# Quarter loads with semaphores of their own, operand sums by adding transfers, one low split from GpSimd to VectorE

## The chip, the cores and the metric

One NeuronCore of a Trainium2 chip runs the whole program. The metric is the device time of one execution in microseconds. Four compute engines matter: TensorE (PE, the matrix products), VectorE (DVE), ScalarE (ACT) and GpSimd (POOL). SyncE (SP) issues the loads from memory.

## What is computed

The program runs two blocks over 512 tokens of width 1024, in float32. The first is an attention block; the second has two layers, each with a mixer and this gated feed-forward part, where D_FF is 2816:

```python
def gated_conv_ffn(x, w_gate, w_up, conv_w, conv_b, w_down):
    g = jnp.einsum('bsd,df->bsf', x, w_gate)
    g = causal_dwconv3(g, conv_w) + conv_b
    up = jnp.einsum('bsd,df->bsf', x, w_up)
    return jnp.einsum('bsf,fd->bsd', jax.nn.silu(g) * up, w_down)
```

The change touches the gate and up products of this part and nothing else. It is run twice, once for each layer.

## The kernel before

**Split operands.** Each float32 operand of a product is used as two float32r pieces, high and low. ACT copies the value into the high piece, then DVE or POOL subtracts the high piece from the value into the low piece. A product runs three passes: high by high, high by low, low by high. So each weight tile costs one ACT copy (`w_hi`, `act_seventh`), one subtraction (`w_lo`, `seventh_low`) and 3 matmuls for each 128 rows of depth.

**The 22 tiles of D_FF.** The first four (`PLAIN = 4`) are *plain*: each has a gate unit and an up unit, eight units of 24 matmuls with 512 columns. For each tile there follows the convolution (`tap` on ACT, `taps` on DVE), silu (ACT), a scaling by the norm (`scaled`, POOL), the product with up (`plain_hidden`, DVE) and the split of the result (`plain_hi`, `plain_low`). While they run, the operands of the later tiles are prepared: `dve_x_token` writes the normalised tokens `x_tok`, `pool_x` forms four sums of its parts (`x_sum`, T1N to T4), and `act_x` and `dve_x` split seven operands into `XS`.

**The pairs.** The other 18 tiles use seven half-size products p1 to p7 in place of eight for a tile's gate and up together. A product is 12 matmuls of 256 columns. `SEVEN` gives their order in a turn: p1, p4, p3, p2, p6, p5, p7; p4 and p3 belong to the pair of the turn before (`OF_LAST`). Each uses a quarter of the weights, 128 x 512: u1, u2 of up, g1, g2 of gate, or a sum. The sums are `e = u1 + u2` (`first_sum`, POOL, for p5), `u1 += g1` (`third_sum`, a transfer that adds, for p7), `g1 += e` (`second_sum`, POOL, for p6) and `g2 += g1` (`fourth_sum`, a transfer that adds, for p3). POOL issues both kinds of transfer.

**What orders the work.** Every engine has its own queue, written out by hand, and semaphores tie them together. One turn of the pair loop is `period(i, fs)` on each engine: PE in `periods` of `pe_ffn`; ACT splits weights three products ahead (`hi_ahead`), once the product four back has freed the slot; DVE follows with `lo_ahead`, except for the positions in `POOL_LO = (5, 6)`, which are p5 and p7 and are split low by POOL. The turn of POOL is `first_sum` and `third_sum` of the next pair, `fourth_sum` of this one, the low splits of p5 and p7, then `second_sum` of the next pair. `load_pair` on SP loads the quarters of a pair in the order u1, g1, u2, g2, into buffers that alternate from pair to pair: u1 waits for the low split of p7 of the pair two back, g1 for its `fourth_sum`, u2 for the low split of p4 of the pair before and g2 for that of p3. All four count on one semaphore, and `loaded` waits for all four:

```python
def loaded(eng, layer, i, gs):
    eng.wait_ge(sem(f"pair_load{gs % 2}"), num(64 * (N_PAIR // 2 * layer + (gs - PLAIN) // 2 + 1), i, 128))
```

`first_sum` waits for it, and so does ACT for the high splits of p1, p2 and p4.

Lines to follow: L2506 the quarter loads, L2559 the matmuls of the pairs, L2614 the high and L2620 the low split of a quarter, L2799 `first_sum`, L2804 `third_sum`, L2811 `second_sum`, L2816 `fourth_sum`, L2661 `pool_x`, L2636 `act_x`, L2644 and L2646 `dve_x`, L2651 the tokens, L393 and L397 the plain unit with its low pass last, L410 the other plain units, L351 and L367 the high and low split of a plain unit, L2857 the taps, L2792 `scaled`, L2908 the sum that p4 waits for.

## Time and profile before

| | |
|---|---|
| median of 3 runs | 1818.08 us (1818.07 to 1819.58) |
| the profiled execution | 1823.57 us, its span 1821.9 us |
| PE busy | 1719.3 us (94%) |
| DVE busy | 1126.7 us (62%) |
| ACT busy | 892.1 us (49%) |
| POOL busy | 649.6 us (36%) |
| mean TensorE clock granted | 0.987 |

The span is what the profiler saw between the first and the last instruction; the execution's own time lies 1.7 us above. Busy shares are means over the whole program, in which the feed-forward products of the two layers are two stretches: about 862 to 1145 us and 1410 to 1690 us. All times below are microseconds from the start of the span, unless marked ns.

### The profile page before, as it was taken

Reading aid. Unit: us, or ns where it says so; the run is one execution under the profiler, and the core shown is the slowest. Engines: PE = TensorE matmul, PEld = TensorE weight load, DVE = VectorE, ACT = ScalarE, POOL = GpSimd, SP = SyncE. Lnnn points to the kernel's source line nnn. Section 1 sums busy time; section 2 is a strip of 40 time slices with the busy share of each in tenths; the row PEclk is TensorE's granted clock in tenths of the full one; section 3 lists DMA queues with packets and bytes.
Section 4 is the critical chain, followed back from the end, with each engine's and each line's share of the span. In section 5 each row is a group of like instructions: output and inputs, shape, how many; then the busy total and the mean of one; then the engine's idle time right before and its main releaser. Section 6 shows DMA issues by size and latency. Waiting matters only on the chain.

```text
span 1821.9 us, 29445 instructions
## 1 busy us (share of the span) xinstructions
PE 1719.3 (94%) x9907; PEld 1494.8 (82%) x9907; DVE 1126.7 (62%) x1967; ACT 892.1 (49%) x1677; POOL 649.6 (36%) x733
## 2 busy tenths in 40 slices
PE   7999999999999999999878889999999888889998
PEld 6788789999878888888678888888887678888887
DVE  6677767777743345754777777433355777877332
ACT  6676766666632233333355555323454455555222
POOL 3555666565410001001355665010013355665000
PEclk9999999999999999999999999999999999999999
DMA  4111123323233342233345554432332345554332
GB/s 132 50 50 54 50 59 83 83 70 82 70 92 92 92 144 76 70 98 94 92 103 135 125 129 111 136 99 88 93 93 81 92 100 128 138 130 108 107 95 87
DMA packets 294704, 173.58 MB, mean 95 GB/s; under 512 B 13807, under 2 KB 279922, under 8 KB 294610
## 3 DMA queue, kind: packets, MB, share of 16 engines
q1 hardware_dynamic: 281714, 148.69, 28.4%
q0 software_dynamic: 12704, 23.34, 7.3%
q8 instruction: 54, 0.88, 0.2%
q10 hardware_dynamic: 192, 0.33, 0.1%
q14 instruction: 40, 0.33, 0.1%
HBM read 147.02 MB, written 2.16 MB: 82 GB/s over the span
## 4 chain that ended last, share of the span: by engine, by line
PE 61%; DVE 16%; issue 8%; POOL 6%; ACT 5%; DMA 4%; DVEq 0%; ACTq 0%; POOLq 0%
PE ps L410 37%; PE ps L2559 8%; PE ps L1026 3%; DVE w_split L2620 3%; PE ps L3023 2%; DVE w_split L367 2%; PE ps L876 2%; DMA w_raw_b<-in_w_ffn_gate_dram 2%; DMA w_raw<-in_w_ffn_gate_dram 2%; POOL e_sum L2799 1%; POOL w_split L2620 1%; DVE tmp L1369 1%; PE ps L889 1%; DVE arena_r L1374 1%; PE ps L855 1%
## 5 line engine op out<-in xcount | busy, mean ns | idle before, releaser
L410 PE MATMUL ps<-arena_r,w_split 128*128 128x512 f32 x2094 | 486.3, 393 | 15.7 <-DVE w_split L367 13.9
L410 PEld LDWEIGHTS ps<-arena_r,w_split 128*128 128x128 f32 x2094 | 394.8, 189 | 104.4 <-DVE w_split L367 17.2
L410 PE MATMUL ps<-u,w_split 128*128 128x512 f32 x1641 | 400.0, 395 | 0.0
L367 DVE TENSOR_TENSOR w_split<-w_raw,w_split 128x1024 fp32r<-128x1024 f32 x149 | 188.9, 1268 | 297.1 <-ACT w_split L351 297.0
L351 ACT CAST w_split<-w_raw 128x1024 fp32r<-128x1024 f32 (+4 forms) x249 | 213.2, 874 | 300.4 <-PE ps L410 264.8
L410 PEld LDWEIGHTS ps<-u,w_split 128*128 128x128 f32 x1641 | 304.0, 188 | 62.9 <-issue 0.5
L2559 PE MATMUL ps<-xs_u,w_split 128*128 128x256 f32 x1728 | 235.8, 291 | 55.8 <-POOL w_split L2620 47.5
L2559 PEld LDWEIGHTS ps<-xs_u,w_split 128*128 128x128 f32 x1728 | 219.1, 195 | 65.3 <-DVE tmp L2915 31.6
L1977 POOL TENSOR_TENSOR tmp<-tmp 128x512 f32<-128x512 f32 x33 | 46.7, 1416 | 261.1 <-ACT tmp L1933 232.4
L365 POOL TENSOR_TENSOR w_split<-w_raw,w_split 128x256 fp32r<-128x256 f32 x168 | 123.0, 763 | 23.7 <-ACT w_split L351 23.7
L1974 POOL COPY tmp<-tmp 128x512 f32<-128x512 f32 x5 | 3.2, 649 | 349.0 <-ACT tmp L1933 183.4
L2559 PE MATMUL ps<-xs_b,w_split 128*128 128x256 f32 x864 | 119.8, 290 | 3.1 <-DVE ps L2908 3.1
L2559 PEld LDWEIGHTS ps<-xs_b,w_split 128*128 128x128 f32 x864 | 111.7, 196 | 4.0 <-DVE w_split L2620 3.6
L2620 DVE TENSOR_TENSOR w_split<-w_raw_b,w_split 128x512 fp32r<-128x512 f32 x90 | 105.1, 1169 | 13.3 <-ACT w_split L2614 12.1
L1026 PE MATMUL ps<-u,w_split 128*128 128x264 f32 x768 | 105.8, 287 | 2.1 <-DVE arena_r L1394 1.8
L1097 ACT ACTIVATE tmp<-ps,stats 128x144 f32<-128x144 f32 (+3 forms) x128 | 69.4, 542 | 76.7 <-DVE stats L1361 74.5
L2620 DVE TENSOR_TENSOR w_split<-w_raw,w_split 128x512 fp32r<-128x512 f32 x90 | 97.4, 1083 | 13.3 <-ACT w_split L2614 12.0
L1026 PEld LDWEIGHTS ps<-u,w_split 128*128 128x128 f32 x768 | 98.6, 188 | 4.7 <-DVE arena_r L1394 2.7
L1595 POOL TENSOR_TENSOR tmp<-tmp,ones 128x48 f32<-128x48 f32 x128 | 44.9, 351 | 152.8 <-DVE tmp L1369 152.7
L2614 ACT CAST w_split<-w_raw 128x512 fp32r<-128x512 f32 x108 | 67.1, 621 | 46.5 <-PE ps L2559 41.5
L2614 ACT CAST w_split<-w_raw_b 128x512 fp32r<-128x512 f32 x108 | 66.9, 621 | 45.7 <-PE ps L2559 33.9
L1361 DVE CUSTOM_DVE_ANT_0 ps<-ps,tmp 128x144 f32<-128x144 f32 (+3 forms) x128 | 65.6, 513 | 23.6 <-issue 22.0
(335 smaller groups left out, 2675.0 us busy)
## 6 DMA issues: line engine op xcount, KB each, us to landing
w_raw<-in_w_in_dram SPq DMA_DIRECT2D x118, 256.0 KB, 3.1
w_raw<-in_w_ffn_down_dram SPq DMA_DIRECT2D x64, 256.0 KB, 3.0
w_raw<-in_w_ffn_gate_dram SPq DMA_DIRECT2D x52, 256.0 KB, 3.2
w_raw<-in_w_ffn_up_dram SPq DMA_DIRECT2D x52, 256.0 KB, 3.2
w_raw_b<-in_w_ffn_up_dram SPq DMA_DIRECT2D x36, 256.0 KB, 3.2
w_raw_b<-in_w_ffn_gate_dram SPq DMA_DIRECT2D x36, 256.0 KB, 3.2
w_raw_b<-w_raw_b POOLq DMA_DIRECT2D x36, 256.0 KB, 4.3
w_raw<-w_raw POOLq DMA_DIRECT2D x36, 256.0 KB, 3.7
```

Of the source, the lines that this page charges most:

```text
L351: ins = act.copy(dst, src)
L365: ins = eng.tensor_tensor(lo[:, at_:at_ + n], r[:, at_:at_ + n], hi[:, at_:at_ + n], ALU.subtract)
L367: ins = eng.tensor_tensor(lo, r, hi, ALU.subtract)
L410: last = pe.matmul(out_ap, w_tile(c, ws, k - n0), moving(k, ms), start=start and n == 0, stop=stop and n == len(total) - 1, skip_group_che ...
L1026: ins = pe.matmul(bank(b, 0, HALF), w_tile(c + j, ws, k), u[:, k, ms, half * HALF:(half + 1) * HALF], start=k == 0 and n == 0, stop=k == K ...
L1097: act.activation(probs(b), scored(b), ACT.Exp, bias=neg[:, b:b + 1], scale=-1.0, accum_out=rs[:, b:b + 1]) \
L1361: dve.tensor_tensor_reduce(out=scored(b), in0=scored(b), in1=mask, scale=1.0, scalar=3.0e38, op0=ALU.add, op1=ALU.min, accum_out=neg[:, b: ...
L1595: pool.tensor_tensor(dst, repeated(prob[:, b % 2, 0:META], 3), repeated(ones[:, 0:META], 3), ALU.mult) \
L1977: ins = pool.tensor_tensor(acc[:, 0, :], acc[:, 0, :], sq[:, n % 2, :], ALU.add)
L2559: ins = pe.matmul(out_, split_slot(layer, fs, pos, ws)[:, kk * P:(kk + 1) * P], XS[kind][:, kk, ms, :], start=kind in ("p1", "p2", "p5") a ...
L2614: act.copy(split_slot(layer, fs, pos, HI), quarter(layer, gs, WEIGHT_OF[kind])).then_inc(sem("s_hi"), 1)
L2620: eng.tensor_tensor(split_slot(layer, fs, pos, LO), src, split_slot(layer, fs, pos, HI), ALU.subtract) \
```

## The change

Four things are altered, all in the feed-forward part.

1. The single count of quarter loads becomes four kinds: `up_load` for u1 and u2, `g1_load`, `g2_load` (each for even and odd pairs). `first_sum` waits for the two up quarters, `third_sum` for g1 as well, and ACT for the quarter that it reads.
2. `POOL_LO` is `(6,)`: the low split of p5 moves from POOL to DVE, at its place in `lo_ahead`.
3. `pool_x` (four additions on POOL) is replaced: ACT writes the first term of each sum into `x_sum` (`act_x_begin`, four copies of 128 x 1024, with a sign), and five transfers issued by POOL add the rest (`pool_x_add`). T4 is now built from T1N by two transfers, where it was T2 minus a part.
4. The plain stage is written in another order. All units from the third on run their low pass last (they wait for the high split, and for the low one only before the last 8 matmuls); before, only the third did. Convolution and hidden values of plain tiles go to two PSUM banks (`plain_conv`) and no longer to `cnv` and `hid`.

```diff
-POOL_LO = (5, 6)
+POOL_LO = (6,)
+LOADS = {"u1": "up", "u2": "up", "g1": "g1", "g2": "g2"}
...
-        def loaded(eng, layer, i, gs):
-            eng.wait_ge(sem(f"pair_load{gs % 2}"), num(64 * (N_PAIR // 2 * layer + (gs - PLAIN) // 2 + 1), i, 128))
+        def loaded(eng, layer, i, gs, part):
+
+            per = 32 if part == "up" else 16
+            eng.wait_ge(sem(f"{part}_load{gs % 2}"), num(per * (N_PAIR // 2 * layer + (gs - PLAIN) // 2 + 1), i, 2 * per))
...
-                if not (isinstance(i, int) and gs < PLAIN + 2):
+                if isinstance(i, int) and gs < PLAIN + 2:
+                    pe.wait_ge(sem("ffn_a_lo"), FT * layer + gs - 1)
+                else:
                     pe.wait_ge(sem("ffn_a_done"), per_tile(layer, i, gs, 2))
...
+                if j >= 2:
+                    pe.wait_ge(sem("w_hi"), c0 + j + 1)
+                    product_low_last(pe, bank(j % 4), c0 + j, moving, range(KT), True, lambda: w_ready(pe, c0 + j), True) \
+                        .then_inc(sem("w_used"), 1)
+                    continue
...
+        def act_x_begin(act, layer, m):
+
+            act.wait_ge(sem("x_dve"), X_STEPS * layer + KT)
+            dst, first, sign = ((T1N, B12, -1.0), (T4, B21, -1.0), (T2, B22, 1.0), (T3, B12, -1.0))[m]
+            act.activation(dst, first, ACT.Copy, scale=sign).then_inc(sem("x_hi"), 1)
...
+        def pool_x_add(pool, layer, m):
+
+            begun = (X_BEGUN + len(X_ORDER)) * layer
+            pool.wait_ge(sem("x_hi"), begun + (1, 2, 3, 2, 4)[m])
+            if m == 2:
+                pool.wait_ge(sem("x_sum"), 48 * layer + 16)
+            elif m == 3:
+                pool.wait_ge(sem("x_sum"), 48 * layer + 16)
+                pool.wait_ge(sem("x_fourth"), 32 * layer + 16)
+            elif m == 4:
+                pool.wait_ge(sem("x_sum"), 48 * layer + 32)
+            dst, term = ((T1N, B11), (T4, B22), (T2, T1N), (T4, T1N), (T3, B22))[m]
+            pool.dma_start(dst, term, accum_op=ALU.add).then_inc(sem("x_fourth" if m in (1, 3) else "x_sum"), 16)
...
             def first_sum(i, gs):
-                loaded(pool, layer, i, gs)
+                loaded(pool, layer, i, gs, "up")
...
             def third_sum(i, gs):
+                loaded(pool, layer, i, gs, "g1")
                 pool.wait_ge(sem("summed_w"), summed_to(layer, i, gs, 1))
...
             scaled(0)
-            pool_x(pool, layer, 0)
-            pool_x(pool, layer, 1)
+            pool_x_add(pool, layer, 0)
+            pool_x_add(pool, layer, 1)
             scaled(1)
-            pool_x(pool, layer, 2)
-            pool_x(pool, layer, 3)
+            first_sum(0, PLAIN)
+            pool_x_add(pool, layer, 2)
+            pool_x_add(pool, layer, 3)
+            third_sum(0, PLAIN)
+            pool_x_add(pool, layer, 4)
             scaled(2)
-            first_sum(0, PLAIN)
-            third_sum(0, PLAIN)
             second_sum(0, PLAIN)
             scaled(3)
...
             plain_gate(0)
             w_lo(dve, c0 + 2)
+            taps(0, 0, plain_conv(0))
             dve_x_token(dve, layer, range(0, 4))
-            taps(0, 0, cnv[:, 0, :])
+            w_lo(dve, c0 + 3)
             dve_x_token(dve, layer, range(4, KT))
-            w_lo(dve, c0 + 3)
             plain_hidden(0)
```

**POOL, one turn of the pair loop.** Before (`w_raw` and `w_raw_b` hold the quarters of odd and even pairs, `e_sum` the sum e, `w_split` the split weights):

```order
L2799 TENSOR_TENSOR e_sum<-w_raw_b 128x512
L2804 DMA w_raw_b<-w_raw_b 128x512
L2816 DMA w_raw<-w_raw 128x512
L2620 TENSOR_TENSOR w_split<-e_sum,w_split 128x512
L2620 TENSOR_TENSOR w_split<-w_raw,w_split 128x512
L2811 TENSOR_TENSOR w_raw_b<-w_raw_b,e_sum 128x512
```

Now:

```order
L2827 TENSOR_TENSOR e_sum<-w_raw_b 128x512
L2833 DMA w_raw_b<-w_raw_b 128x512
L2845 DMA w_raw<-w_raw 128x512
L2624 TENSOR_TENSOR w_split<-w_raw,w_split 128x512
L2840 TENSOR_TENSOR w_raw_b<-w_raw_b,e_sum 128x512
```

The first of the two low splits (p5, out of `e_sum`) has left the queue; the rest keeps its order.

**DVE, the same turn, from one p4 sum to the next.** Before:

```order
L2908 TENSOR_TENSOR ps<-ps,up_right 128x256
L2620 TENSOR_TENSOR w_split<-w_raw,w_split 128x512 x2
L2921 TENSOR_TENSOR tmp<-ps,tmp 128x256
L2857 SCALAR_TENSOR_TENSOR ps<-tmp,vec,ps 128x512 x2
L2915 TENSOR_TENSOR tmp<-ps,tmp 128x256
L2620 TENSOR_TENSOR w_split<-w_raw_b,w_split 128x512
L2620 TENSOR_TENSOR w_split<-w_raw,w_split 128x512
L2927 SCALAR_TENSOR_TENSOR ps<-ps,tmp 128x512
L2620 TENSOR_TENSOR w_split<-w_raw,w_split 128x512
```

Now:

```order
L2938 TENSOR_TENSOR ps<-ps,up_right 128x256
L2624 TENSOR_TENSOR w_split<-w_raw,w_split 128x512 x2
L2624 TENSOR_TENSOR w_split<-e_sum,w_split 128x512
L2951 TENSOR_TENSOR tmp<-ps,tmp 128x256
L2887 SCALAR_TENSOR_TENSOR ps<-tmp,vec,ps 128x512 x2
L2945 TENSOR_TENSOR tmp<-ps,tmp 128x256
L2624 TENSOR_TENSOR w_split<-w_raw_b,w_split 128x512
L2624 TENSOR_TENSOR w_split<-w_raw,w_split 128x512
L2957 SCALAR_TENSOR_TENSOR ps<-ps,tmp 128x512
L2624 TENSOR_TENSOR w_split<-w_raw,w_split 128x512
```

The split of p5 stands between the splits for p2 and p6 and the sum of the gate's right half (L2951), on which the taps wait.

**POOL, the plain stage.** Before:

```order
L2792 TENSOR_TENSOR tmp<-tmp 128x512
L2661 TENSOR_TENSOR x_sum<-x_tok 128x1024
L2661 TENSOR_TENSOR x_sum<-x_sum,x_tok 128x1024
L2792 TENSOR_TENSOR tmp<-tmp 128x512
L2661 TENSOR_TENSOR x_sum<-x_tok 128x1024
L2661 TENSOR_TENSOR x_sum<-x_sum,x_tok 128x1024
L2792 TENSOR_TENSOR tmp<-tmp 128x512
L2799 TENSOR_TENSOR e_sum<-w_raw_b 128x512
L2804 DMA w_raw_b<-w_raw_b 128x512
L2811 TENSOR_TENSOR w_raw_b<-w_raw_b,e_sum 128x512
```

Now:

```order
L2820 TENSOR_TENSOR tmp<-tmp 128x512
L2679 DMA x_sum<-x_tok 128x4x256 x2
L2820 TENSOR_TENSOR tmp<-tmp 128x512
L2827 TENSOR_TENSOR e_sum<-w_raw_b 128x512
L2679 DMA x_sum<-x_sum 128x1024 x2
L2833 DMA w_raw_b<-w_raw_b 128x512
L2679 DMA x_sum<-x_tok 128x4x256
L2820 TENSOR_TENSOR tmp<-tmp 128x512
L2840 TENSOR_TENSOR w_raw_b<-w_raw_b,e_sum 128x512
```

Four additions have become five transfers of 512 KB. The last of them stands ahead of the third `scaled`, and waits for the third transfer to land.

## Rows read from the trace of the kernel before

**Rows 1.** The page's first line.

```profile
span 1821.9 us, 29445 instructions
```

**Rows 2.** By stretch: us, busy PE, PEld, DVE, ACT, POOL, clock, DMA share, GB/s.

```profile
1043.62:1114.95 71.33, 62.61 (x505) 61.05 (x505) 57.02 (x73) 41.48 (x79) 43.67 (x37) 1.00 0.56 133
...
884.92:932.01 47.09, 35.88 (x156) 28.69 (x157) 38.83 (x35) 22.16 (x31) 27.17 (x16) 0.93 0.36 91
1429.30:1476.38 47.08, 34.81 (x156) 27.83 (x157) 38.82 (x35) 22.24 (x31) 27.09 (x16) 0.95 0.36 90
```

**Rows 3.** Who waited for whom, 1043.62 to 1114.95: total, times, longest.

```profile
PE ps L2559 <- POOL w_split L2620: 10.3, 7, 1.6
...
DVE ps L2857 <- ACT ps L2727: 5.6, 6, 1.1
```

**Rows 4.** Timeline of one turn: start, duration, engine, line, operation, [idle before].

```profile
1054.57 2.58 DVE L2620 TENSOR_TENSOR w_split<-w_raw,w_split 128x512 fp32r<-128x512 f32 x1
...
1055.48 1.70 PE L2559 MATMUL ps<-xs_u,w_split 128*128 128x256 f32 x12 [1.46 <-POOL w_split L2620]
...
1057.96 0.37 SPq L2506 DMA_DIRECT2D w_raw_b<-in_w_ffn_up_dram  x1
1058.27 1.18 DVE L2620 TENSOR_TENSOR w_split<-w_raw_b,w_split 128x512 fp32r<-128x512 f32 x1
...
1059.47 0.37 SPq L2506 DMA_DIRECT2D w_raw_b<-in_w_ffn_gate_dram  x1
...
1062.56 1.29 POOL L2799 TENSOR_TENSOR e_sum<-w_raw_b 128x512 f32<-128x512 f32 x1 [3.67 <-DMA w_raw_b<-in_w_ffn_gate_dram]
1062.88 3.02 PE L2559 MATMUL ps<-xs_u,w_split 128*128 128x256 f32 x24
...
1064.75 1.20 POOL L2816 DMA_DIRECT2D w_raw<-w_raw  x1
1065.32 1.92 POOL L2620 TENSOR_TENSOR w_split<-e_sum,w_split 128x512 fp32r<-128x512 f32 x1
...
1066.56 1.93 POOL L2620 TENSOR_TENSOR w_split<-w_raw,w_split 128x512 fp32r<-128x512 f32 x1
1067.37 1.69 PE L2559 MATMUL ps<-xs_u,w_split 128*128 128x256 f32 x12 [1.47 <-POOL w_split L2620]
```

**Rows 5.** Line L2620 on DVE: duration in ns, min/median/max.

```profile
L2620 DVE TENSOR_TENSOR w_split<-w_raw_b,w_split x90: 676/693/3867, 921.4 to 1674.4; 128x512 fp32r<-128x512 f32 x90
```

**Rows 6.** Timeline of PE: plain units, then products of pairs 4 and 20.

```profile
888.82 13.93 PE L410 MATMUL ps<-arena_r,w_split 128*128 128x512 f32 x48 [3.91 <-DVE w_split L367]
...
916.65 5.74 PE L410 MATMUL ps<-arena_r,w_split 128*128 128x512 f32 x24 [1.16 <-DVE w_split L367]
...
922.23 1.59 PE L2559 MATMUL ps<-xs_u,w_split 128*128 128x256 f32 x12
...
932.01 1.70 PE L2559 MATMUL ps<-xs_u,w_split 128*128 128x256 f32 x12 [1.24 <-POOL w_split L2620]
...
1127.07 1.70 PE L2559 MATMUL ps<-xs_u,w_split 128*128 128x256 f32 x12 [1.60 <-POOL w_split L2620]
...
1476.38 2.93 PE L2559 MATMUL ps<-xs_u,w_split 128*128 128x256 f32 x12 [1.16 <-POOL w_split L2620]
...
1671.55 1.70 PE L2559 MATMUL ps<-xs_u,w_split 128*128 128x256 f32 x12 [0.61 <-POOL w_split L2620]
```

**Rows 7.** Timeline 884 to 905: units split, last tokens, third operand sum.

```profile
884.64 1.03 ACT L351 CAST w_split<-w_raw 128x1024 fp32r<-128x1024 f32 x1
...
887.55 1.21 DVE L367 TENSOR_TENSOR w_split<-w_raw,w_split 128x1024 fp32r<-128x1024 f32 x1
...
899.57 3.38 POOL L2661 TENSOR_TENSOR x_sum<-x_tok 128x1024 f32<-128x1024 f32 x1
```

**Rows 8.** DMA issues of the page: KB each, median us to landing.

```profile
big<-in_x_dram SPq DMA_DIRECT2D x4, 512.0 KB, 5.4
```

**Rows 9.** Line L2816 (`fourth_sum`, 256 KB each): from issue to landing.

```profile
DMA to landing us min/median/max: 3.3/4.3/4.8
```

More of the change, by code:

```diff
@@ L247, in hybrid_blocks_kernel @@
         cnv, at = view(tmp, at, 2, SEQ)
-        hid, at = view(tmp, at, 1, SEQ)
+        at += SEQ
         rbc_ffn, at = view(tmp, at, 1, SEQ)
@@ L2506, in load_pair @@
                 sp.dma_start(quarter(layer, gs, name).rearrange("p (k n) -> p k n", k=4), src) \
[L2507 removed]
+                    .then_inc(sem(f"{LOADS[name]}_load{gs % 2}"), 16)
         def load_ffn(sp, layer):
@@ L2601, in act_seventh @@
             if kind in ("p1", "p2", "p4"):
-                loaded(act, layer, i, gs)
+                loaded(act, layer, i, gs, LOADS[WEIGHT_OF[kind]])
             else:
@@ L2672, in tap @@
                 if f > 1:
-                    act.wait_ge(sem("ffn_a_done"), FT * layer + f - 1)
-                act.activation(cnv[:, f % 2, :], gpad[:, f % 2, 0:SEQ], ACT.Copy, scale=ffn_vec(layer, 0, f)) \
+                    act.wait_ge(sem("ffn_a_lo"), FT * layer + f - 1)
+                act.activation(plain_conv(f), gpad[:, f % 2, 0:SEQ], ACT.Copy, scale=ffn_vec(layer, 0, f)) \
                     .then_inc(sem("ffn_tap"), 1)
@@ L2678, in silu @@
                 act.wait_ge(sem("ffn_conv"), 2 * FT * layer + 2 * f + 2)
-                act.activation(cnv[:, f % 2, :], cnv[:, f % 2, :], ACT.Silu, bias=ffn_vec(layer, 3, f)).then_inc(sem("ffn_silu"), 1)
+                act.activation(cnv[:, f % 2, :], plain_conv(f), ACT.Silu, bias=ffn_vec(layer, 3, f)) \
+                    .then_inc(sem("ffn_silu"), 1)
             def plain_hi(f):
                 act.wait_ge(sem("ffn_a_done"), FT * layer + f + 1)
-                act.copy(a_r[:, f, HI, :], hid[:, 0, :]).then_inc(sem("ffn_a_hi"), 1)
+                act.copy(a_r[:, f, HI, :], plain_conv(f)).then_inc(sem("ffn_a_hi"), 1)
             def plain_unit(j):
@@ L2713, in act_ffn @@
             silu(3)
+            act_x(act, layer, "p4")
             act_seventh(act, layer, 0, *ORDER[2])
```

90 lines of the change are left out of this document (42 added, 48 removed).

## The prediction

> **What bounds the kernel now.** I read the busy times by stretch first, to see where PE is not full. Over six turns of the pair loop PE is busy 62.61 of 71.33 us, and over the plain stage of either layer 35.88 or 34.81 of 47.1 us [rows 2]. The first is 8.7 us lost in six turns, the second 11 to 12 us lost once in each layer. Both stretches are what the change rewrites.
>
> Next, the table of waits says who ends PE's idle time in the loop: 10.3 us in six turns, behind POOL's low split L2620, never more than 1.6 us at once [rows 3]. That is one stop per turn. The timeline of a turn says which [rows 4]: the 24 matmuls of p2 and p6 end at 65.90 (1062.88 + 3.02), and the next product, p5, starts at 1067.37, 0.13 us after the end of the first of two low splits on POOL (1065.32 + 1.92). p5 is one of the two products that POOL splits.
>
> Why is POOL late each time? Follow the same rows backwards. The split stands behind `fourth_sum` and `third_sum`, behind `first_sum` at 1062.56, which waited 3.67 us for a load; that load is g2, issued at 1059.47, because DVE's split of p3 ended at 59.45 (1058.27 + 1.18). That split's buffer came free when the p5 that began at 1055.48 had run. So the turn closes on itself: p5, high split, low split of p3, load of g2, `first_sum`, the queue of POOL, p5. It takes 1067.37 - 1055.48 = **11.89 us**, of which PE works all but 1.47. PE's own turn is therefore 10.42 us.
>
> Over all, the first p5 of a layer to the one 16 turns later takes 1127.07 - 932.01 = 195.06 and 1671.55 - 1476.38 = 195.17 us [rows 6]: 12.20 us a turn. The 0.3 us above 11.89 are the longer first turn and turns in which PE runs at the lower clock: the first p5 of layer 1 takes 2.93 us in place of 1.70 [rows 6].
>
> **The change part by part.** The sum is made against the profiled execution, 1823.57 us; its span is 1821.9 [rows 1]. The median of the runs is 5.5 us below that, so I take 5.5 off at the end.
>
> *The loop, p5 on DVE.* This cuts the circle where it bites: p5 needs DVE's split, whose inputs (`e`, made a turn before) are long there. POOL's queue is shorter by one split, 1.24 us (1066.56 - 1065.32). p7, still on POOL, runs 1.5 us after p5 and has that much more time. *The separate semaphores* let `first_sum` start when u2 has landed: issued at 1057.96 against 1059.47, so 1.5 us earlier. Both act on the same circle; neither costs an instruction on PE. What is late next has three candidates.
>
> (a) PE itself: 10.42 us.
>
> (b) A circle of loads: `fourth_sum` is issued 2.19 us after `first_sum` begins (1064.75 - 1062.56), lands 4.3 us later [rows 9], then g1 and u2 are issued, about 0.5 us, and the next `first_sum` follows 3.1 us after its load's issue (1062.56 - 1059.47). Sum 10.1 us; 9.1 with the shortest landing.
>
> (c) DVE. It is busy 57.02 / 6 = 9.50 us a turn [rows 2], but not by its own work: a low split takes 0.69 us when nothing is in its way [rows 5], and 2.58 and 1.18 us beside POOL's [rows 4]. Both excesses, 1.89 and 0.49, make 2.4 us a turn. Without them DVE's turn is 7.1, and with the moved split 7.8. Then there is a wait for ACT ahead of the taps, 5.6 / 6 = 0.93 [rows 3]; together 8.7 before any blocking. POOL goes from four operations with SBUF inputs to three, and no two splits stand back to back any more. If the blocking is between half of the old and all of it, 1.2 to 2.4, DVE's turn is 9.9 to 11.1.
>
> All three lie near 10.4, and DVE's queue is in fixed order, so not every turn will fit: I take the middle between 10.42 and 11.1, **10.8 us**. Gain: 32 turns x (12.20 - 10.8) = **45 us**. Bounds: 10.42 gives 57, and 11.6 (turns 0.3 better than 11.89) gives 19.
>
> A rule speaks against the moved split. The DVE split of 2.58 us ended at 1057.15; POOL's second split ends at 1068.49, so in the turn before at about 1056.60 [rows 4]. 0.55 us later DVE was done, nearly its own 0.69 [rows 5]: it had been blocked, and then ran. The Trainium skill says the same (SBUF — State Buffer, Who interferes with whom): a DVE instruction with two SBUF inputs and a GpSimd one that reads SBUF exclude each other, whole instruction by whole instruction. By it the moved split is one more that can be caught; the price is the rival below.
>
> *The plain stage.* PE stops 3.91 us before the fourth unit, whose low split DVE runs at 887.55, after all tokens [rows 6, 7]. Now its high split stands before silu (it was at 884.64, behind it), its low split behind four tokens only, at about 884 to 885, and its first 16 matmuls need the high piece alone. That stop goes: 3.9 us. The later plain units had their low splits behind DVE splits of operands that POOL's additions blocked; POOL's additions take 3.38 us each [rows 7], two pairs of them, and are gone. I walked the new order with these durations (plain unit 5.74, copy of 1024 columns 1.03, DVE split 1.21 [rows 6, 7]): the eight units end at about 913.5, where the first pair product now starts at 922.23 [rows 6]. Two units took 13.93 us behind the stop, and not 2 x 5.74, with the granted clock at 0.93 of full in this stretch [rows 2, 6], that is partly at 1.2 in place of 2.4 GHz; without the stop the clock may stay up, which the walk takes for granted.
>
> But the pair's first products need the operand sums. The transfers add 512 KB each; no row shows such a one. Bounds: 4.3, as the adding transfer of half the size [rows 9], and 8.6, twice it; a plain load of 512 KB takes 5.4 [rows 8]. I take 5.5, nearest to that row. T1N starts when ACT's first copy is done, about 889, and lands by 895. T2 stands behind `first_sum` on POOL (quarters landed, about 899.5; issued 901.5), lands at 907; T3 waits for it, is issued by 908.5 and lands at 913 to 914. Behind T3 stand `scaled` of the third tile and with it DVE's `plain_hidden`, `plain_gate` and the split for the first pair product: p1 at about 914. p2 stands behind T3's copy and split on ACT and DVE: about 918 to 919. p6 follows at 921, p5 at 922.5, against 932.01. Less 1 us for slips: **8 us** a layer, 16 in all. Bounds: with the walk's stops gone, 11; with transfers of 8.6 us, three in series add 6 of which T1N's is hidden, so 8 - 5 = 3.
>
> By the Trainium skill (DMA: Bandwidth & Descriptors, Anatomy of one DMA) a transfer issued by GpSimd would take 2.0 us plus its bytes at 436 GB/s, an estimate of 3.2 us for these. It gives 2.6 for the 256 KB ones, where the row has 4.3, so the row decides; by the rule the plain stage would gain 2 us more a layer.
>
> *ACT* gets four copies of 1.03 us in a stretch where it is busy 22.16 of 47.09 us [rows 2]; they cost nothing while no high split waits behind them. Two stand ahead of the splits of units 5 and 7, which have over 2 us to spare in the walk. *PSUM* for the plain convolution changes neither count nor size, and takes one SBUF input from DVE's subtraction, so nothing.
>
> Sum: 45 + 16 = **61 us**. 1823.6 - 61 = 1762.6, less 5.5: **1757 us**.
>
> **The rivals.** A measurement of this kernel can tell about 0.2%, 3.6 us, from no change.
>
> 1. *DVE becomes the bound.* The moved split is caught as often as the others: 1.2 us on average (0.69 plus its share of the blocking), so 9.50 + 1.2 + 0.93 = 11.6 us a turn. Gain 32 x 0.6 = 19 plus 16: about **1783**. For it: five splits a turn become six, one of them straight after the moment when `first_sum` starts. Against it: POOL has one operation less. Chance 0.22.
> 2. *The operand sums come late.* Each transfer 8.6 us or more, POOL's queue held behind the third: plain stage gains 3 or nothing, the loop as forecast: 1818 - 45 - 3 = **1770**. Chance 0.10.
> 3. *Slower.* Each of POOL's three operations catches a DVE split from its first moment: 1.3 + 1.9 + 1.9 = 5.1 us (`first_sum` and a split of rows 4, `second_sum` taken as long as a split), so 7.8 + 5.1 + 0.93 = 13.8 us a turn, and 32 x 1.6 = 51 us lost against 16 won: **1853**. It decides from a DVE turn of 12.7 on (12.2 + 16/32). Against it: POOL's four operations a turn now cost DVE 2.4 us, not 7. Chance 0.06.
> 4. *Nothing gained in the loop*, since p7 remains on POOL and waits in p5's place. POOL's split of p7 ended 68.49 - 67.24 = 1.25 us after that of p5, about when p7 is due; with 1.24 less in front and 1.5 earlier loads this is unlikely, and would still leave the plain stage. With that one lost too, 1818. Chance 0.04.
>
> **How the numbers follow.** Forecast 0.58, rivals 0.22, 0.10, 0.06, 0.04. Faster by over 0.2%: the first three, 0.90; within: 0.04; slower: 0.06. The range takes in the best bounds, 57 + 22 = 79 (1739), and the first two rivals with 11.6 us a turn and a plain stage of 3 a layer, 19 + 6 = 25 (1793): 1739 to 1794.
>
> **What would show it.** In the pair loop the wait of PE behind POOL's low split should fall from 1.5 us a turn to nearly nothing, and p5 should repeat every 10.4 to 11.1 us. DVE's busy share there should rise from 80% to about 90%, and POOL's `first_sum` should wait for an up load, not a gate load. In the plain stage PE should run units 3 and 4 without a stop, and the first pair product should start some 8 us earlier after the layer's first unit. I am wrong if PE now waits for DVE (its p4 sum, L2908 before, or its splits) more than 0.5 us a turn, or if PE's stop has only moved to p7 or to the first pair products.

## The result and the profile after

The changed kernel takes **1806.25 us** (median of 3 runs, 1806.0 to 1807.41) against 1818.08 us: a ratio of 0.9934, with a 95% interval of 0.9911 to 0.9956. It is 12 us faster, where 61 us were forecast; 1757 us and the range of 1739 to 1794 us are both missed. The direction is right.

The page of the changed kernel, first line and the busy times, for [rows 1]:

```profile
span 1804.6 us, 29513 instructions
...
PE 1704.6 (94%) x9907; PEld 1485.9 (82%) x9907; DVE 1102.2 (61%) x2003; ACT 896.7 (50%) x1685; POOL 582.4 (32%) x699
```

**Where the difference lies.** Each layer can be cut at instructions that both kernels have: the norm's product (L1984, now L1985, the one beside the first plain unit), the first p3 of the pair loop, and the first product of the down projection. From norm to p3 (the plain stage and the first, longer turn of the pairs) the layers took 66.66 and 67.32 us before and take 66.52 and 66.52 now. From p3 to the down projection (17 turns) they took 204.84 and 204.30 and take 200.07 and 196.17. So the loop gives 12.9 us and the plain stage 0.9. The other 3.5 us between the two profiles lie ahead of the first feed-forward part, where nothing was changed; the medians differ by 11.8 us.

The 12.9 us are no even gain. Counted from p3 to p3, the median of the first sixteen turns was 11.93 us in layer 0 and 11.91 in layer 1, and is 11.88 and 11.57 now: the usual turn of layer 0 has hardly changed. But four turns of the kernel before took 15.73, 14.00, 13.54 and 13.58 us, and the longest one now takes 12.33. In each of the four PE stopped 1.8 to 2.8 us for POOL's split of p5 and then ran at the lower clock (granted over the 5 us from 994: 0.50 of full):

```profile
994.32 2.92 PE L2559 MATMUL ps<-xs_u,w_split 128*128 128x256 f32 x12 [2.77 <-POOL w_split L2620]
```

Less the shorter turns right behind them, these four make up some 7 of the 12.9 us. That is read from one profiled execution of each kernel.

By stretch: four turns of the loop, the plain stage from its third unit to the first pair product, and the first products of the pairs. The columns are those of [rows 2].

```profile
1039.97:1087.48 47.51, 41.43 (x336) 40.56 (x337) 37.22 (x53) 27.36 (x53) 22.61 (x20) 1.00 0.58 133
881.35:916.67 35.32, 27.36 (x122) 22.37 (x120) 24.16 (x28) 16.80 (x21) 12.03 (x10) 0.92 0.89 186
916.67:932.00 15.33, 10.56 (x51) 10.00 (x52) 11.29 (x13) 8.37 (x15) 8.06 (x7) 0.64 0.30 64
```

Four turns take 47.51 us, 11.88 a turn, and DVE is busy for 78% of them, POOL for 48%. No engine is full, and yet such a turn lasts as long as the one of [rows 4].

**The loop.** Who waited for whom, 1039.97 to 1111, as [rows 3]:

```profile
POOL e_sum L2827 <- DMA w_raw<-in_w_ffn_up_dram: 10.7, 3, 3.6
...
PE ps L2564 <- DVE ps L2957: 9.9, 7, 1.6
```

The wait behind POOL's split is gone, and one of the same size stands at another product: PE waits for L2957 on DVE, which is `hidden`, the product of silu and up. The product that waits is p1 of the next pair. It writes the PSUM bank that the pair two back used, and `hidden` reads that bank last. The timeline of one turn shows on what `hidden` hangs:

```profile
1063.72 1.68 PE L2564 MATMUL ps<-xs_u,w_split 128*128 128x256 f32 x12 [1.49 <-DVE ps L2957]
...
1065.44 0.37 ACT L2749 COPY tmp<-ps 128x256 f32<-128x256 f32 x1 [0.28 <-PE ps L2564]
1065.70 0.62 ACT L2618 CAST w_split<-w_raw_b 128x512 fp32r<-128x512 f32 x1
1066.13 1.29 POOL L2827 TENSOR_TENSOR e_sum<-w_raw 128x512 f32<-128x512 f32 x1 [3.62 <-DMA w_raw<-in_w_ffn_up_dram]
1066.36 1.60 DVE L2624 TENSOR_TENSOR w_split<-w_raw_b,w_split 128x512 fp32r<-128x512 f32 x1 [0.48 <-ACT w_split L2618]
...
1066.75 1.59 PE L2564 MATMUL ps<-xs_t,w_split 128*128 128x256 f32 x12
...
1067.89 0.68 DVE L2963 TENSOR_TENSOR arena_r<-ps,arena_r 128x512 f32 x1
...
1068.49 0.68 DVE L2624 TENSOR_TENSOR w_split<-e_sum,w_split 128x512 fp32r<-128x512 f32 x1
...
1069.09 0.41 DVE L2951 TENSOR_TENSOR tmp<-ps,tmp 128x256 f32<-128x256 f32 x1
...
1069.63 0.69 ACT L2755 ACTIVATE ps<-tmp,vec 128x512 f32<-128x512 f32 x1 [0.64 <-DVE tmp L2951]
...
1070.47 1.66 DVE L2887 SCALAR_TENSOR_TENSOR ps<-tmp,vec,ps 128x512 f32<-128x512 f32 x2 [0.97 <-ACT ps L2755]
...
1072.26 0.69 ACT L2760 ACTIVATE tmp<-ps,vec 128x512 f32<-128x512 f32 x1 [0.65 <-DVE ps L2887]
...
1073.13 1.27 POOL L2840 TENSOR_TENSOR w_raw<-w_raw,e_sum 128x512 f32<-128x512 f32 x1 [2.08 <-DVE w_split L2624]
...
1073.49 1.47 DVE L2624 TENSOR_TENSOR w_split<-w_raw_b,w_split 128x512 fp32r<-128x512 f32 x1 [0.44 <-ACT w_split L2618]
```

Read it as one chain (times without their leading 10: 65.40 is 1065.40). p1 ends at 65.40; ACT copies its result and splits the next weight high; DVE splits it low, in 1.60 us in place of 0.69, beside `first_sum`; then, with no idle time between them, `hidden_low`, the **moved split of p5** (68.49) and the gate's right half (69.09); then tap on ACT, taps on DVE, silu on ACT, which ends at 72.95. DVE now runs another low split, 1.47 us beside `second_sum`, and only then `hidden`:

```profile
1074.88 0.69 DVE L2957 SCALAR_TENSOR_TENSOR ps<-ps,tmp 128x512 f32<-128x512 f32 x1
1075.62 1.57 PE L2564 MATMUL ps<-xs_u,w_split 128*128 128x256 f32 x11 [1.56 <-DVE ps L2957]
```

p1 to p1: 1075.62 - 1063.72 = **11.90 us**, a circle that closes on itself. Four of its steps on DVE are in it by their place in the queue alone, since `hidden` needs nothing of them: the split beside `first_sum`, `hidden_low`, the moved split, and the split beside `second_sum`. The moved one takes 0.68 us; the two blocked ones take 0.91 and 0.78 more than their own 0.69.

The first three do not cost their sum. The gate's right half needs the product p3 as well, which PE runs behind p1 and p4 and ends at 68.34 (1066.75 + 1.59). DVE comes to it at 69.09. So the three together delay it by 0.75 us, and that takes two of them at once: without the blocking, or without the moved split, DVE would come to it at about 68.4 (an estimate from these durations), when p3 has just ended. At the other end of the chain the split beside `second_sum` holds `hidden` for 1.93 us after silu (74.88 - 72.95).

**The plain stage.** PE's timeline, from the last low pass of the eight units, as [rows 6]:

```profile
906.74 1.98 PE L398 MATMUL ps<-arena_r,w_split 128*128 128x512 f32 x8
916.67 2.90 PE L2564 MATMUL ps<-xs_u,w_split 128*128 128x256 f32 x12 [7.96 <-DVE arena_r L2901]
920.82 2.93 PE L2564 MATMUL ps<-xs_u,w_split 128*128 128x256 f32 x12 [1.26 <-DVE w_split L2624]
927.26 4.60 PE L2564 MATMUL ps<-xs_u,w_split 128*128 128x256 f32 x24 [3.51 <-ACT tmp L2749]
```

The units run back to back, 5.44 us each, and end at 908.72, which is 39.3 us after the norm's product (869.46); before it was 49.5 us (922.39 - 872.86). These 10 us are all given back: PE stops for 7.96, 1.26 and 3.51 us, two products take 2.9 us in place of 1.6 at a clock of 0.64, and the 24 matmuls behind them 4.60 us in place of 3.02. The timeline of POOL and DVE and the transfers' landing tell why:

```profile
902.10 2.07 POOL L2827 TENSOR_TENSOR e_sum<-w_raw_b 128x512 f32<-128x512 f32 x1 [10.05 <-DMA w_raw_b<-in_w_ffn_up_dram]
904.12 1.77 POOL L2679 DMA_DIRECT2D x_sum<-x_sum  x2
...
909.78 1.28 POOL L2679 DMA_DIRECT2D x_sum<-x_tok  x1 [3.02 <-DMA x_sum<-x_sum]
910.35 3.10 DVE L2657 SCALAR_TENSOR_TENSOR xs_u<-x_sum,xs_u 128x1024 fp32r<-128x1024 f32 x1 [7.33 <-ACT xs_u L2643]
910.56 1.79 POOL L2820 TENSOR_TENSOR tmp<-tmp 128x512 f32<-128x512 f32 x1
...
DMA to landing us min/median/max: 5.1/6.8/10.0
```

`first_sum` waits 10.05 us for an up quarter, T2 stands behind it and goes out at 904.12, T3 waits for T2, and the third `scaled`, on which the hidden value of the third tile and p1 hang, stands behind T3. DVE's own queue holds that value a little longer still: ahead of it stands the low split of T2, which waited 7.33 us and then took 3.10 beside the third `scaled` (to 913.45, where `scaled` ended at 912.35). The DMA engines are busy for 0.89 of the stretch from 881.35 to 916.67.

### The profile page after: what moved, and what is told of

It reads as the page before. It is cut to its first block, busy times and chain, and to the rows that moved or that the text cites. A ratio compares the mean times of both kernels' runs of the same rounds, so it can differ in the third digit from the quotient of the medians.

```text
span 1804.6 us, 29513 instructions
## 1 busy us (share of the span) xinstructions
PE 1704.6 (94%) x9907; PEld 1485.9 (82%) x9907; DVE 1102.2 (61%) x2003; ACT 896.7 (50%) x1685; POOL 582.4 (32%) x699
## 4 chain that ended last, share of the span: by engine, by line
PE 62%; DVE 15%; issue 11%; ACT 7%; POOL 2%; DMA 1%; DVEq 0%; ACTq 0%; POOLq 0%
PE ps L411 37%; PE ps L2564 9%; PE ps L1027 3%; DVE ps L2887 3%; PE ps L3053 2%; ACT w_split L2618 2%; PE ps L877 2%; DVE ps L2957 1%; DVE tmp L1370 1%; DVE w_split L2624 1%; DVE arena_r L1375 1%; PE ps L890 1%; ACT ps L2755 1%; PE ps L856 1%; ACT tmp L1098 1%
## 5 line engine op out<-in xcount | busy, mean ns | idle before, releaser
L411 PE MATMUL ps<-arena_r,w_split 128*128 128x512 f32 x1854 | 425.2, 390 | 1.8 <-POOL w_split L366 1.5
L411 PEld LDWEIGHTS ps<-arena_r,w_split 128*128 128x128 f32 x1854 | 347.2, 188 | 77.0 <-POOL w_split L366 1.9
L368 DVE TENSOR_TENSOR w_split<-w_raw,w_split 128x1024 fp32r<-128x1024 f32 x149 | 179.1, 1202 | 298.3 <-ACT w_split L352 298.1
L2564 PE MATMUL ps<-xs_u,w_split 128*128 128x256 f32 x1728 | 230.1, 291 | 68.4 <-DVE ps L2957 43.0
L2564 PE MATMUL ps<-xs_b,w_split 128*128 128x256 f32 x864 | 116.1, 284 | 2.0 <-DVE ps L2938 2.0
L2564 PEld LDWEIGHTS ps<-xs_b,w_split 128*128 128x128 f32 x864 | 107.6, 189 | 3.0 <-DVE w_split L2624 2.4
L2624 DVE TENSOR_TENSOR w_split<-w_raw_b,w_split 128x512 fp32r<-128x512 f32 x90 | 86.1, 956 | 19.7 <-ACT w_split L2618 18.3
L2624 DVE TENSOR_TENSOR w_split<-w_raw,w_split 128x512 fp32r<-128x512 f32 x90 | 82.0, 911 | 19.5 <-ACT w_split L2618 17.8
L2887 DVE SCALAR_TENSOR_TENSOR ps<-tmp,vec,ps 128x512 f32<-128x512 f32 x88 | 66.4, 755 | 38.1 <-ACT ps L2755 33.9
```

Of the source, the lines that this page charges most:

```text
L368: ins = eng.tensor_tensor(lo, r, hi, ALU.subtract)
L411: last = pe.matmul(out_ap, w_tile(c, ws, k - n0), moving(k, ms), start=start and n == 0, stop=stop and n == len(total) - 1, skip_group_che ...
L2564: ins = pe.matmul(out_, split_slot(layer, fs, pos, ws)[:, kk * P:(kk + 1) * P], XS[kind][:, kk, ms, :], start=kind in ("p1", "p2", "p5") a ...
L2624: eng.tensor_tensor(split_slot(layer, fs, pos, LO), src, split_slot(layer, fs, pos, HI), ALU.subtract) \
L2887: dve.scalar_tensor_tensor(out=c, in0=gpad[:, gs % 2, tap:tap + SEQ], scalar=ffn_vec(layer, tap, at_tile(dve, i, gs)), in1=c, op0=ALU.mult ...
```

## The experiments

All kernels compute the whole function. The ratios are against runs of the kernel before that were made together with each experiment (medians of 1817.51 to 1818.91 us). Two questions: what holds the loop at 11.9 us a turn, and what ate the plain stage's 10 us. In the diffs, position 4 of a turn is the place at which the splits of the next p1 are made, 5 and 6 those of the next p4 and p3, and 2 that of p5. H is the account of the chain through `hidden`.

### One part alone, put into the kernel before

```diff
-POOL_LO = (5, 6)
+POOL_LO = (6,)
```

> The kernel before with one line changed: POOL_LO = (6,), so that DVE splits p5. Theory H (a circle through the hidden values: p1 of a pair reuses the PSUM bank of the pair two back and waits for DVE's product hidden, which stands behind the end of p3, the gate's right half, tap, taps, silu; the moved split stands in that chain, ahead of the gate's right half): PE's wait moves from POOL's split of p5 to DVE's hidden ahead of p1, a turn takes 11.5 to 11.9 us, time 1808 to 1818. Rival L (the loads set the turn, since first_sum still waits for g2): PE waits for POOL's split of p7, turn 11.3 to 11.9, 1800 to 1815. The two differ in what PE waits for.

Measured: 1809.71 us (1808.26 to 1812.27), 0.9951 of before, 0.9935 to 0.9967.

The loads alone:

```diff
+LOADS = {"u1": "up", "u2": "up", "g1": "g1", "g2": "g2"}
...
             def first_sum(i, gs):
-                loaded(pool, layer, i, gs)
+                loaded(pool, layer, i, gs, "up")
...
             def third_sum(i, gs):
+                loaded(pool, layer, i, gs, "g1")
```

> The kernel before with the loads' semaphores of their own alone; POOL still splits p5 and p7. Theory H: first_sum starts 1.5 us earlier, POOL's split of p5 is in time, and the chain to hidden is shorter by the 0.7 us that the moved split adds in the changed kernel: turn 11.0 to 11.4 us, 34 turns, 1792 to 1806; faster than the changed kernel's loop. Rival: POOL's two splits one behind the other still block a DVE split for 1.9 us, which lands on the same chain: turn 11.6 or more, 1808 to 1816.

Measured: **1796.98 us** (1794.73 to 1800.87), 0.9873 (0.9856 to 0.9889).

Both edits together:

> Both loop edits (own semaphores, p5 split on DVE) in the kernel before; plain stage and operand sums untouched. Both theories: the loop runs as in the changed kernel, 11.5 to 11.9 us a turn with PE waiting ahead of p1 for hidden. If the plain stage of the changed kernel gives nothing, as its trace says (1.25 us later in layer 0, 0.8 earlier in layer 1, from the norm's product to the second p1), this runs at 1804 to 1808, as the changed kernel; if the plain stage had gained as forecast, 1820.

Measured: 1809.28 us (1807.74 to 1812.69), 0.9950 (0.9933 to 0.9967), 1.3 us above the edge of what was expected if the plain stage gives nothing.

PE's waits from 1000 to 1100 us (some nine turns), with the split alone:

```profile
PE ps L2559 <- DVE ps L2908: 5.0, 9, 0.7
PE ps L2559 <- POOL w_split L2620: 3.3, 9, 0.5
PE ps L2559 <- DVE ps L2927: 0.2, 1, 0.2
```

With the loads alone:

```profile
PE ps L2562 <- POOL w_split L2623: 6.2, 7, 1.0
PE ps L2562 <- DVE ps L2931: 1.1, 1, 1.1
```

With both:

```profile
PE ps L2562 <- DVE ps L2931: 13.1, 9, 1.8
```

What follows, against 1818.91 us: the loads' semaphores are worth 22 us by themselves, and the moved split 9. Together they are worth 10, within the intervals no more than the split alone. On top of the loads, the moved split **costs** 12 us. The wait for `hidden` (L2927 before, L2931 here) that I expected with the split alone was a miss: there p4's sum and POOL's split of p7 hold PE. It comes with both. And since the kernel with both has neither the transfers nor the new plain order and takes nearly the time of the changed kernel, these two are together worth little.

Why it takes both is read from the timelines. With the split alone `first_sum` starts late and, in the turn shown, blocks no split of DVE ahead of p3's end; the moved split is done before p3, and the gate's right half follows p3 at once:

```profile
1064.97 1.59 PE L2559 MATMUL ps<-xs_t,w_split 128*128 128x256 f32 x12
...
1066.67 0.43 DVE L2921 TENSOR_TENSOR tmp<-ps,tmp 128x256 f32<-128x256 f32 x1
```

That is 0.11 us after p3's end (1066.56), where the changed kernel took 0.75. The earlier loads make `first_sum` early, it then blocks the split ahead of the moved one, and only so does the moved one reach into the chain.

### The moved split taken back out

```diff
-POOL_LO = (6,)
+POOL_LO = (5, 6)
```

> The changed kernel with POOL_LO = (5, 6) again: POOL splits p5 and p7. Against the run with the loads' semaphores alone (1797.0) it differs in the plain stage and operand sums only. Theory H: the loop is that run's, 11.2 to 11.3 us a turn; plain stage nets nothing, so 1793 to 1801. Rival: moving the split to DVE was needed once the plain stage is rewritten, 1806 or more.

Measured: 1794.46 us (1793.63 to 1794.84), 0.9867 (0.9851 to 0.9884), as expected: 12 us faster than the changed kernel, the same 12 as between the two kernels above.

### Hidden ahead of the low split of p4

```diff
                     lo_ahead(i, fs, 4)
-                    lo_ahead(i, fs, 5)
                 if carried:
                     hidden(i, fs - 1)
                 if begun:
+                    lo_ahead(i, fs, 5)
                     lo_ahead(i, fs, 6)
```

> The changed kernel with DVE's product hidden ahead of the low split of p4 instead of behind it, nothing else. Theory H: hidden starts when silu is done, some 1.9 us earlier, p1 no longer stops (7 of 7 turns did, 1.5 us each), and the turn goes to 10.4 to 10.9 us: 34 turns x 1.0 = 25 to 40 us off 1806, so 1766 to 1781. Rival 1 (DVE has too much to do, 78% busy plus fixed order): the wait only moves to p4 or p3, turn above 11.3, 1797 or more. Rival 2 (circle of loads): PE then waits for POOL's split of p7, 1790 to 1800.

Measured: 1790.87 us (1788.81 to 1793.43), 0.9845 (0.9828 to 0.9861). Its waits of PE, 1000 to 1100 us:

```profile
PE ps L2564 <- DVE ps L2938: 6.9, 9, 1.0
PE ps L2564 <- POOL w_split L2624: 0.6, 1, 0.6
```

The wait for `hidden` is gone and 15 us with it, so the chain was the bound. A turn is now some 11.2 us and not 10.4 or 10.9: PE waits for p4's sum (L2938) instead, 0.8 us a turn, as rival 1 had it. The time is 10 us above the upper edge of what H gave.

The same move where the split of p5 is still POOL's, on top of the loads alone:

> The kernel before with the loads' semaphores of their own and DVE's hidden ahead of the low split of p4; POOL still splits p5. In the run with the semaphores alone PE waited 0.9 us a turn for POOL's split of p5 and only in one turn of nine for hidden. Theory H: hidden is not what binds there, so the reordering gives 0 to 5 us: 1792 to 1798. Rival (the same reordering gave 15 us in the changed kernel and does so anywhere): 1782 to 1788.

Measured: 1811.58 us (1809.98 to 1812.61), 0.9960 (0.9946 to 0.9974), 14.6 us **slower** than without the move. A clear miss, and it says what bounds that kernel. Its timeline, and that of the kernel with the loads alone, at the same place of a turn:

```profile
1061.86 1.99 DVE L2623 TENSOR_TENSOR w_split<-w_raw,w_split 128x512 fp32r<-128x512 f32 x2
...
1063.41 0.37 SPq L2509 DMA_DIRECT2D w_raw<-in_w_ffn_up_dram  x1
```

```profile
1061.55 0.68 DVE L2623 TENSOR_TENSOR w_split<-w_raw,w_split 128x512 fp32r<-128x512 f32 x1
...
1062.40 0.37 SPq L2509 DMA_DIRECT2D w_raw<-in_w_ffn_up_dram  x1
```

With `hidden` first, the split of p4 ends later, the load of u2 that waits for it goes out later (3.75 us after p5's start at 1059.66, against 2.45 after its start at 1059.95), `first_sum` after it (6.89 against 6.24), and behind that POOL's queue of two splits:

```profile
PE ps L2562 <- POOL w_split L2623: 10.6, 9, 1.4
```

So the circle of loads, the old one, is what bounds as long as POOL splits for p5; the chain through `hidden` bounds once DVE does and the loads come early. One place in DVE's queue serves the one and harms the other.

### The moved split behind the gate's right half

```diff
-                if carried and begun:
-                    lo_ahead(i, fs, 2)
                 if carried:
                     add_gate_right(i, fs - 1)
+                if carried and begun:
+                    lo_ahead(i, fs, 2)
```

> The changed kernel with DVE's low split of p5 behind the sum of the gate's right half instead of ahead of it, nothing else. Theory H: the chain from the end of p3 to hidden loses the 0.7 us that the moved split adds, so the turn falls by up to 0.7 us, 34 turns, 1782 to 1796. Rival (the split costs by being on DVE at all, wherever it stands): 1802 to 1808.

Measured: 1799.87 us (1794.85 to 1801.9), 0.9909 (0.9893 to 0.9926); the interval just overlaps that of the changed kernel. The median lies between H's range and the rival's, in neither: a gain of 6 us, where up to 0.7 us a turn was expected. Its profiled execution is the fastest of its runs, 4 to 7 us below the others. There a turn of layer 0 is 11.31 us, 0.59 less than 11.90, where the split that left the chain takes 0.68; layer 1, where the turn was 11.6 already, gains 0.2. Still the same chain, with less in each wait:

```profile
PE ps L2564 <- DVE ps L2957: 8.9, 9, 1.2
```

### The plain stage

POOL issues the transfers ahead of `first_sum`, and the third `scaled` ahead of T3:

```diff
             scaled(1)
-            first_sum(0, PLAIN)
             pool_x_add(pool, layer, 2)
             pool_x_add(pool, layer, 3)
+            first_sum(0, PLAIN)
+            scaled(2)
             third_sum(0, PLAIN)
             pool_x_add(pool, layer, 4)
-            scaled(2)
```

> The changed kernel with POOL's plain stage reordered: the transfers for T2 and T4 stand ahead of first_sum (which waited 10.0 us for the up quarters), and the third scaled ahead of T3's transfer. Theory Q (the gain of the plain stage was lost in POOL's queue): T2 is issued some 10 us earlier, p1 of the first pair starts 4 to 7 us earlier in each layer, and the lower clock of the first products (2.90 in place of 1.6 us) goes with the stop: 8 to 18 us, time 1788 to 1798. Rival T (the transfers and the loads together are what is slow; DMA engines 0.89 busy there): T2 lands late wherever it is issued and the quarters later still, p1 gains 2 us or less, 1802 or more.

Measured: 1804.64 us (1803.67 to 1806.4), 0.9928 (0.9912 to 0.9945): nothing gained that stands clear of the noise, the expectation missed, and the time is that of its rival. From the timeline of the plain stage:

```profile
895.24 0.89 POOL L2679 DMA_DIRECT2D x_sum<-x_sum  x1 [2.49 <-ACT xs_u L2643]
...
904.25 1.06 ACT L2643 ACTIVATE xs_u<-x_sum 128x1024 fp32r<-128x1024 f32 x1 [1.79 <-DMA x_sum<-x_sum]
...
907.47 1.29 POOL L2827 TENSOR_TENSOR e_sum<-w_raw_b 128x512 f32<-128x512 f32 x1 [7.61 <-DMA w_raw_b<-in_w_ffn_up_dram]
...
920.91 2.93 PE L2564 MATMUL ps<-xs_u,w_split 128*128 128x256 f32 x12 [4.68 <-DVE w_split L2624]
```

Counted from the norm's product (at 870.14 here, 869.46 in the changed kernel), T2 goes out 9.6 us sooner. It lands at 904.25: it takes 9.0 us, where it took 5.1 behind the loads. And the up quarter that `first_sum` waits for lands 4.7 us later (907.47 against 902.10). The first four quarter loads of layer 0 took 5.6/7.0/7.7 us to land in the changed kernel (min/median/max), here they take 7.3/9.0/11.4, and before 4.0/4.6/4.8. What the one wins the other loses. p1 starts 4.0 us sooner, where the rival gave 2 or less, but p2 only 0.6 (920.91 against 920.82). p2's high split stands behind T3's on ACT, and T3's transfer still stands behind `first_sum`: it goes out 40.4 us after the norm's product here and 40.3 there. A kernel with T3 ahead of `first_sum` as well was not run.

The transfers replaced by the old additions, in the new plain order:

```diff
+            pool.tensor_tensor(dst, in0, in1, op).then_inc(sem("x_sum"), 1)
-            pool.dma_start(dst, term, accum_op=ALU.add).then_inc(sem("x_fourth" if m in (1, 3) else "x_sum"), 16)
...
             scaled(1)
+            pool_x(pool, layer, 2)
+            pool_x(pool, layer, 3)
+            scaled(2)
             first_sum(0, PLAIN)
-            pool_x_add(pool, layer, 2)
-            pool_x_add(pool, layer, 3)
             third_sum(0, PLAIN)
-            pool_x_add(pool, layer, 4)
-            scaled(2)
```

> The changed kernel with the four operand sums as additions on POOL again, ahead of first_sum as in the kernel before, and without ACT's four copies; plain stage order, loop and loads as changed. Theory Q and rival T both: no wait for a transfer, p1 of the first pair 5 to 8 us earlier, 1786 to 1797. If additions on POOL block DVE's splits as they did in the kernel before, units 5 to 7 of the plain stage stop again and the time is 1800 to 1808.

Measured: **1796.73 us** (1795.62 to 1799.56), 0.9884 (0.9868 to 0.9901), at the upper edge of what was expected. p1 of the first pair starts 4.6 us earlier after the norm's product, and one stop of 1.66 us between the last units comes back. From norm to p3 it takes 61.89 and 61.68 us, against 66.52. The loop's edits do not touch this stretch: with both of them and the old plain stage it took 66.63 and 66.64. So the new order of the plain stage is worth 4.8 to 5.6 us a layer over the kernel before, and the transfers, with ACT's four copies and their place in POOL's queue, take 4.6 to 4.8 of it away. The first four quarter loads now land in 4.1/4.7/5.0 us, as before. The run before says that the place of T2 and T4 alone is not it.

### Together

The additions on POOL and `hidden` ahead:

> Operand sums as additions on POOL (9.5 us under the changed kernel when alone) together with hidden ahead of the low split of p4 (15.4 us when alone). If the two places are independent, the gains add up: 1779 to 1785. If one hides the other: 1788 or more.

Measured: 1782.47 us (1781.46 to 1783.76), 0.9812 (0.9795 to 0.9828). The two gains add up.

With the moved split behind the gate's right half as well:

> The run before this with the split of p5 behind the gate's right half as well. With hidden already ahead, PE waits for the sum of up's right half before p4, which stands behind POOL's second_sum and ACT's high split of p3, not behind the chain. Theory H: the earlier silu buys 0 to 0.4 us a turn, 1768 to 1782.

Measured: **1773.99 us** (1773.14 to 1777.23), 0.9762 (0.9745 to 0.9778), the best of all, 44 us below the kernel before and 32 below the changed one. PE there waits for p4's sum (L2919), 0.7 us a turn:

```profile
PE ps L2564 <- DVE ps L2919: 6.3, 9, 1.1
```

A last one moved p3's high and low split behind p4's sum:

```diff
                     add_up_right(i, fs - 1)
+                if carried and begun:
+                    seventh_low(dve, layer, i, fs, 2)
...
                     lo_ahead(i, fs, 5)
-                    lo_ahead(i, fs, 6)
```

> The run before this, and the split of p3 (ACT high, DVE low) moved one place back, behind the copy and the sum that p4 waits for. In the run with hidden first ACT held that copy 1.4 us while its split of p3 waited for the adding transfer of g2 (landed 4.6 us after issue). Theory: the turn goes to 10.6 to 11.0 us, 34 turns, 1757 to 1772. Rival (DVE blocked by second_sum is what holds the sum): no gain over the run before.

Measured: 1776.15 us (1774.41 to 1778.06), 0.9773 (0.9756 to 0.9789), no gain, a miss:

```profile
PE ps L2564 <- POOL w_split L2624: 5.0, 9, 0.8
```

PE waits for POOL's split of p7 in place of p4's sum. The later split of p3 would hold back the load of g2, and `fourth_sum` stands in POOL's queue ahead of that split; this path was read from the waits and the order, and no run tests it.

## Why the prediction was wrong

**What bounded the kernel before: right.** The circle p5, split of p3, load of g2, `first_sum`, POOL's queue, p5 [rows 4] was the bound. Cutting it at either end helps: by the loads 22 us, by the split 9. The 0.3 us between 11.89 and the mean turn of 12.20 are the first turn, 13.2 us from p5 to p5 in either layer, and above all the four turns of 13.5 to 15.7 us, with their stops and the lower clock.

**"What is late next has three candidates": this is the step that failed.** PE, the loads and DVE's total were priced at 10.42, 10.1 and 9.9 to 11.1 us, and 10.8 taken. There was a fourth circle, and it was the longest: p1 waits for `hidden`, and `hidden` for a chain that hops between DVE and ACT five times and takes 11.90 us with the moved split in it. I added up what DVE does in a turn, and not what has to happen in order. DVE's total was not even far off: 37.22 us in four turns is 9.3 a turn, below my 9.9. Of each turn PE lost some 1.5 us, as before, so the usual turn of layer 0 gained next to nothing, that of layer 1 0.3 us, and the loop 13 us, not 45. About half of those 13 came from something the sum did not price apart: the four long turns are gone.

In the trace of before the chain showed in hardly any wait, because it ended just in time. It was there to be read, though. The timeline of that kernel has, in the turn of [rows 4]:

```profile
1057.66 0.69 DVE L2927 SCALAR_TENSOR_TENSOR ps<-ps,tmp 128x512 f32<-128x512 f32 x1
...
1058.43 1.67 PE L2559 MATMUL ps<-xs_u,w_split 128*128 128x256 f32 x12
```

`hidden` ended at 58.35 and p1, which needs it, began at 58.43, as PE finished p7: less than 0.1 us to spare. An instruction of 0.68 us was put into the queue ahead of it. This margin says that the chain was close and had to be added up; it does not say that it would bind. With the split alone moved it did not: in nine turns PE waited 0.2 us for `hidden`, for the moved split found room ahead of p3's end, and the DVE split of 2.58 us ahead of `hidden`, blocked by POOL's two splits, took 1.79 and 1.67. It bound once the loads were early too.

**"Both act on the same circle".** Right as far as it goes, and I drew the wrong end from it: that the two together go further than either. Once the loads come early, POOL's split of p5 is late by 0.7 us a turn only (6.2 us in nine turns), and the moved split lengthens the other chain. The pair of runs with and without it, 12.3 us in the kernel before with the loads and 11.8 in the changed one, shows this at two places.

**The rule against the moved split.** Weighed and priced as an excess of DVE's total, not as a delay on a chain. It is right about the rows: beside `first_sum` the low split takes 1.60 us, beside `second_sum` 1.47, and 0.69 alone. This agrees with the Trainium skill (SBUF — State Buffer, Who interferes with whom), by which a DVE instruction with two SBUF inputs contends with a GpSimd instruction that reads SBUF. In layer 0 it is the split ahead of the moved one that is caught, and the moved one takes 0.68 us; in layer 1 it is the moved one, with 1.14.

**The plain stage.** Half of the step held: the stops between the units went as forecast, and the eight units end 10 us earlier after the norm; the transfer T2 itself landed in 5.1 us, where I took 5.5, though T1N took 7.3 and T3 6.6. The part that failed is "quarters landed, about 899.5": I gave the transfers a price and the loads beside them none. By the norm's product the changed kernel runs 3.4 us ahead of before (869.46 against 872.86), so its `first_sum` at 902.10 is 905.5 in the time of my walk, 6 us late, and T2, issued at 904.12, is 907.5 and not 901.5. u2 was issued only at 895.42 (898.8 in the walk's time), and the four first quarters took 5.6 to 7.7 us, where they took 4.0 to 4.8 before. Everything behind it slipped in turn. The longest transfer took 10.0 us, beyond my upper bound of 8.6. The estimate of 3.2 us by the Trainium skill (DMA: Bandwidth & Descriptors, Anatomy of one DMA) is further off: the shortest of all took 5.1. The gain of 16 us came to about 1. Rival 2, which gave this stage 3 or nothing, was right about its size; its cause, transfers of 8.6 us or more, held only in part, with 6.8 at the median.

**The clock.** My walk took it for granted that it stays up. In place of the stops between units there is one of 7.96 us behind them, and the granted clock over the next 15 us is 0.64 of full: two products of 2.9 us in place of 1.6, and 24 matmuls of 4.60 in place of 3.02, 4.2 us lost.

**The rivals.** Rival 1 gave 11.6 us a turn, and the turns are 11.90 in layer 0 and 11.59 in layer 1. But DVE is not the bound in the sense meant there: it is idle for 22% of the time. Rival 3 did not come. Rival 4 gave nothing gained in the loop because p7 would wait in p5's place; the usual turn of layer 0 did gain next to nothing, but it was p1 that waited. None of them held a loop that gains 13 us together with a plain stage that gains nothing, and so the range stopped at 1794.

**What was to show it.** The wait behind POOL's split went, and `first_sum` waits for an up load: right. DVE's share was to rise to 90% and is 78%: wrong. "I am wrong if PE now waits for DVE more than 0.5 us a turn": it waits 1.5.

**Still open.** Why the turn of layer 1 is 0.3 us shorter was not tried. In its timeline `first_sum` starts later against p1, so that the split ahead of it takes 0.69 us in place of 1.60 and that of p5 1.14 in place of 0.68. The gate's right half then starts 0.32 us after p3's end (1569.93 against 1568.02 + 1.59) and not 0.75, which fits the shorter turn. What sets this phase no run shows. Nor was it tried why four turns of the kernel before had the longer stops.

## What to carry to other kernels

When an edit cuts the binding circle, write down every other circle with its length, above all those through a buffer's reuse, and not only the engines' totals: a chain that ends 0.1 us ahead of its reader is in no table of waits, but an instruction put ahead of it can make it the longest. What it costs is read from the first point where the chain needs something else too: here p3's end, behind which 0.75 us were lost and not the sum of all that stood in the queue. Before a split is moved to another engine, look at what stands behind it in that queue and who waits for that; the place in the queue was worth as much as the engine. A transfer that replaces arithmetic delayed the loads that ran beside it here, so in a stretch where loads are due its price is theirs too.
